# The final norm of the first block moves into the second input projection and into the residual of the last projection

## What was changed

`norm_stage` and the tensor h0 are gone. The second input projection reads x2 itself. It splits x2 with the product of both gains. For the rates it makes two sums over the features: the squares (GpSimd, as before) and the squares weighted with the square of the final norm's gain (VectorE, new). From the first it makes the final norm's rate, from both the second norm's rate, and it spreads both over the partitions; their product is applied at the evictions, and the final norm's rate alone is stored as f_rows. The last projection loads x2 and f_rows, and multiplies each tile of x2 by its gain and by f_rows ahead of the residual addition.

```diff
--- before
+++ after
-def norm_stage(nc, src, dst, gain, eps_col, V, C):
...
-def norm_dense_stage(nc, name, src, w, order, gain, eps_col, V, C, out, make_side):
+def norm_dense_stage(nc, name, src, w, order, gain, eps_col, V, C, out, make_side, inner=None):
...
         spread_ready, rstd_ready = sem("spread_ready"), sem("rstd_ready")
+        gains = V[:, gain:gain + KT]
+        if inner is not None:
+            inner_gain, inner_rows = inner
+            gains = sb("gains", [P, KT])
+            gain_sq, inv_f, inv_sq, mean_2 = sb("gain_sq", [P, KT]), sb("inv_f", [P, DT]), sb("inv_sq", [P, DT]), sb("mean_2", [P, DT])
+            sum_2, rows_f, diag_f = sb("sum_2", [P, SEQ]), sb("rows_f", [P, SEQ]), sb("diag_f", [P, DT, P])
+            gains_ready, sum_2_ready, inv_f_ready, inv_sq_ready, mean_2_ready, diag_f_ready, f_stored = (
+                sem(n) for n in ("gains_ready", "sum_2_ready", "inv_f_ready", "inv_sq_ready", "mean_2_ready", "diag_f_ready", "f_stored"))
         side = make_side(sb, sem, aux, x_raw, sq, sq_sum, acc_free)
         kept = [i for i in range(NT) if side.target(i) is None]
...
             high_part(1)
             for k in range(KT):
                 act.wait_ge(x_loaded[k % 4], 16 * (k // 4 + 1))
-                nc.scalar.activation(x_hi[:, k, :], x_raw[:, k % 4, :], ACT.Copy, scale=V[:, gain + k:gain + k + 1]).then_inc(x_hi_done, 1)
+                if inner is not None and k == 0:
+                    act.wait_ge(gains_ready, 2)
+                nc.scalar.activation(x_hi[:, k, :], x_raw[:, k % 4, :], ACT.Copy, scale=gains[:, k:k + 1]).then_inc(x_hi_done, 1)
                 if k >= 3:
                     act.wait_ge(sum_ready, k - 2)
+                    if inner is not None:
+                        act.wait_ge(sum_2_ready, k - 2)
                 nc.scalar.activation(sq[:, k % 3, :], x_raw[:, k % 4, :], ACT.Square).then_inc(sq_ready, 1)
             high_part(2)
             act.wait_ge(ss_ready, 1)
             nc.scalar.activation(rms[:, :], aux[:, 0, 0:DT], ACT.Sqrt, bias=C[:, eps_col:eps_col + 1], scale=1.0 / DM).then_inc(rms_ready, 1)
+            if inner is not None:
+                act.wait_ge(mean_2_ready, 1)
+                nc.scalar.activation(rms[:, :], mean_2[:, :], ACT.Sqrt, bias=C[:, eps_col:eps_col + 1], scale=1.0 / DM).then_inc(rms_ready, 1)
             act.wait_ge(spread_ready, 1)
             nc.scalar.copy(rstd[:, :], aux[:, 2:4, :].rearrange("p a b -> p (a b)")).then_inc(rstd_ready, 1)
+            if inner is not None:
+                nc.scalar.copy(rows_f[:, :], aux[:, 0:2, :].rearrange("p a b -> p (a b)")).then_inc(rstd_ready, 1)
             side.scalar_first(act)
             for i in range(NT):
                 if i + 3 < NT:
...
                     pe.wait_ge(sum_ready, KT - 1)
                     for t in range(DT):
                         mm = pe.matmul(aux[:, 0, t:t + 1], sq_sum[:, t * P:(t + 1) * P], ones[:, 0:1], start=True, stop=True, skip_group_check=True)
+                    if inner is not None:
+                        pe.wait_ge(sum_2_ready, KT)
+                        for t in range(DT):
+                            mm = pe.matmul(aux[:, 0, DT + t:DT + t + 1], sum_2[:, t * P:(t + 1) * P], ones[:, 0:1], start=True, stop=True,
+                                           skip_group_check=True)
                     mm.then_inc(ss_ready, 1)
                 pe.wait_ge(x_split, k + 1)
...
             pe.wait_ge(diag_ready, 1)
             for h in range(NH):
                 mm = pe.matmul(aux[:, 2 + h, :], ones, diag[:, 4 * h:4 * h + 4, :].rearrange("p a b -> p (a b)"), start=True, stop=True)
+            if inner is not None:
+                pe.wait_ge(diag_f_ready, 1)
+                for h in range(NH):
+                    mm = pe.matmul(aux[:, h, :], ones, diag_f[:, 4 * h:4 * h + 4, :].rearrange("p a b -> p (a b)"), start=True, stop=True)
             mm.then_inc(spread_ready, 1)
-            pe.wait_ge(rstd_ready, 1)
+            pe.wait_ge(rstd_ready, 2 if inner is not None else 1)
             for i in range(NT):
                 if i >= 2:
...
                 nc.vector.tensor_tensor(w_lo[:, j % 3, :], w_raw[:, j % 2, :], w_hi[:, j % 3, :], ALU.subtract).then_inc(w_lo_done, 1)
 
+            if inner is not None:
+                g_f = V[:, inner_gain:inner_gain + KT]
+                nc.vector.tensor_tensor(gains[:, :], V[:, gain:gain + KT], g_f, ALU.mult).then_inc(gains_ready, 1)
+                nc.vector.tensor_tensor(gain_sq[:, :], g_f, g_f, ALU.mult).then_inc(gains_ready, 1)
+                dve.wait_ge(gains_ready, 2)
             low_part(0)
             low_part(1)
             for k in range(KT):
                 dve.wait_ge(x_hi_done, k + 1)
-                nc.vector.scalar_tensor_tensor(out=x_lo[:, k, :], in0=x_raw[:, k % 4, :], scalar=V[:, gain + k:gain + k + 1], in1=x_hi[:, k, :],
+                nc.vector.scalar_tensor_tensor(out=x_lo[:, k, :], in0=x_raw[:, k % 4, :], scalar=gains[:, k:k + 1], in1=x_hi[:, k, :],
                                                op0=ALU.mult, op1=ALU.subtract).then_inc(x_split, 1)
+                if inner is not None:
+                    dve.wait_ge(sq_ready, k + 1)
+                    if k == 0:
+                        ins = nc.vector.tensor_scalar(sum_2[:, :], sq[:, 0, :], gain_sq[:, 0:1], None, ALU.mult)
+                    else:
+                        dve.wait_ge(sum_2_ready, k)
+                        ins = nc.vector.scalar_tensor_tensor(out=sum_2[:, :], in0=sq[:, k % 3, :], scalar=gain_sq[:, k:k + 1], in1=sum_2[:, :],
+                                                             op0=ALU.mult, op1=ALU.add)
+                    ins.then_inc(sum_2_ready, 1)
             low_part(2)
-            dve.wait_ge(rms_ready, 1)
-            nc.vector.reciprocal(inv[:, :], rms[:, :]).then_inc(inv_ready, 1)
+            if inner is not None:
+                dve.wait_ge(rms_ready, 1)
+                nc.vector.reciprocal(inv_f[:, :], rms[:, :]).then_inc(inv_f_ready, 1)
+                dve.wait_ge(inv_f_ready, 1)
+                nc.vector.tensor_tensor(inv_sq[:, :], inv_f[:, :], inv_f[:, :], ALU.mult).then_inc(inv_sq_ready, 1)
+                dve.wait_ge(inv_sq_ready, 1)
+                nc.vector.tensor_tensor(mean_2[:, :], aux[:, 0, DT:2 * DT], inv_sq[:, :], ALU.mult).then_inc(mean_2_ready, 1)
+                nc.vector.tensor_tensor(diag_f[:, :, :], ident.unsqueeze(1).to_broadcast([P, DT, P]),
+                                        inv_f[:, :].unsqueeze(2).to_broadcast([P, DT, P]), ALU.mult).then_inc(diag_f_ready, 1)
+                dve.wait_ge(rms_ready, 2)
+                nc.vector.reciprocal(inv_sq[:, :], rms[:, :]).then_inc(inv_sq_ready, 1)
+                dve.wait_ge(inv_sq_ready, 2)
+                nc.vector.tensor_tensor(inv[:, :], inv_sq[:, :], inv_f[:, :], ALU.mult).then_inc(inv_ready, 1)
+            else:
+                dve.wait_ge(rms_ready, 1)
+                nc.vector.reciprocal(inv[:, :], rms[:, :]).then_inc(inv_ready, 1)
             dve.wait_ge(inv_ready, 1)
             nc.vector.tensor_tensor(diag, ident.unsqueeze(1).to_broadcast([P, DT, P]), inv[:, :].unsqueeze(2).to_broadcast([P, DT, P]),
...
                 nc.gpsimd.tensor_tensor(sq_sum[:, :], sq[:, 0, :] if k == 1 else sq_sum[:, :], sq[:, k % 3, :], ALU.add).then_inc(sum_ready, 1)
+            if inner is not None:
+                pool.wait_ge(rstd_ready, 2)
+                pool.dma_start(inner_rows, rows_f[:, :]).then_inc(f_stored, 16)
             for i in range(NT):
                 if i in kept:
...
             act.dma_start(wg[:, :], router).then_inc(r_loaded, 16)
             act.dma_start(br[:, :], router_b.partition_broadcast(P)).then_inc(bias_loaded, 16)
+            act.dma_start(rows_f[:, :], f_rows).then_inc(rows_loaded, 16)
             high_part(0)
             high_part(1)
...
                         dve.wait_ge(stored[u], 16 * min(i // 2, DT // 2))
                 else:
                     dve.wait_ge(aux_loaded[u], 16 * (i // 2 + 1))
+                    dve.wait_ge(rows_loaded, 16)
+                    stt(out=aux[:, u, :], in0=aux[:, u, :], scalar=V[:, VEC["norm_f"] + n:VEC["norm_f"] + n + 1], in1=rows_f[:, :],
+                        op0=ALU.mult, op1=ALU.mult).then_inc(h0_ready, 1)
+                    dve.wait_ge(h0_ready, n + 1)
                 for h in range(2):
                     hs = slice(h * HALF, (h + 1) * HALF)
...
         @block.gpsimd
         def _(pool):
             def load_aux(i):
-                src = (proj[21 + i] if i < DT else proj[29 + i - DT] if i < 2 * DT else h0[i - 2 * DT])
+                src = (proj[21 + i] if i < DT else proj[29 + i - DT] if i < 2 * DT else x2[i - 2 * DT])
                 pool.dma_start(aux[:, i % 2, :], src).then_inc(aux_loaded[i % 2], 16)
 
...
         dense("up", x1, 8, "w_up", 44, ffn, norm=(VEC["norm2"], eps, DM), mode="ffn")
         dense("down", ffn, 22, "w_down", 8, x2, mode="residual", aux=x1, tokens=HALF)
 
```

(24 more changed lines are left out.)

## The computation

```python
def rmsnorm(x, g):
    xf = x.astype(jnp.float32)
    y = xf * lax.rsqrt(jnp.mean(xf * xf, axis=-1, keepdims=True) + NORM_EPS)
    return y.astype(x.dtype) * g

def first_block(...):
...
        x = x + (jax.nn.silu(a) * b) @ w_ffn_down[l]
    return rmsnorm(x, norm_f_g)

def rmsnorm_2(x, g):
    xf = x.astype(jnp.float32)
    y = xf * lax.rsqrt(jnp.mean(xf * xf, axis=-1, keepdims=True) + EPS)
    return (y * g.astype(jnp.float32)).astype(x.dtype)

def second_block(x, ...):
    h = x
    for l in range(DEPTH):
        u = rmsnorm_2(h, norm1_g[l])
        proj = u @ w_in[l]
...
        merged = jax.nn.sigmoid(g_a) * branch_a + jax.nn.sigmoid(g_b) * branch_b
        h = h + merged @ w_out[l]
        h = h + hier_moe(rmsnorm_2(h, norm2_g[l]), router_wg[l], router_bg[l], router_we[l],
                         router_be[l], exp_w1[l], exp_w3[l], exp_w2[l])
    return h
```

## Baseline

| | before |
|---|---|
| time, median of 3 runs | 3600.62 us (3600.61 to 3602.58) |
| profiled execution, its own time | 3585.2 us |
| profiled execution, span | 3583.3 us |
| TensorE (PE) busy | 3124.6 us, 87% |
| VectorE (DVE) busy | 1539.7 us, 43% |
| ScalarE (ACT) busy | 889.9 us, 25% |
| GpSimd (POOL) busy | 473.4 us, 13% |

### Profiler output for the unedited kernel

The page is one execution under the profiler, slowest core; times in us unless marked ns, Lnnn a source line. Parts: engine busy times, 40 slices in busy tenths (PEclk is TensorE's granted clock), DMA queues, the critical chain, the costliest instruction groups (busy, mean ns, idle before and its releaser), DMA issues. The chain is left out here.

```text
span 3583.3 us, 47692 instructions
## 1 busy us (share of the span) xinstructions
PE 3124.6 (87%) x19758; PEld 2314.4 (65%) x19758; DVE 1539.7 (43%) x2049; ACT 889.9 (25%) x1250; POOL 473.4 (13%) x468
## 2 busy tenths in 40 slices
PE   7999889968999997987699997698879996888786
PEld 6777578856788886766577885566658873333232
DVE  6656335442644444232644454466653423111113
ACT  4333322231211112121333331133343211100000
POOL 2211012210200000000200001243301000111110
PEclk9999679989999998998799999789999997999997
DMA  3332321223222224342422124512026438999998
GB/s 121 119 129 95 113 86 50 74 99 136 87 70 76 70 70 158 142 165 87 164 83 83 71 94 152 182 69 72 37 92 211 172 119 321 423 425 423 424 394 343
DMA packets 148254, 564.52 MB, mean 158 GB/s; under 512 B 20608, under 2 KB 53056, under 8 KB 126952
## 3 DMA queue, kind: packets, MB, share of 16 engines
q1 hardware_dynamic: 103264, 425.74, 31.3%
q0 software_dynamic: 39824, 125.38, 9.3%
q10 hardware_dynamic: 4984, 10.77, 0.8%
HBM read 461.52 MB, written 120.22 MB: 162 GB/s over the span
## 5 line engine op out<-in xcount | busy, mean ns | idle before, releaser
L53 PE MATMUL in_acc<-in_x_hi,in_w_hi 128*128 128x512 f32 x1024 | 411.6, 402 | 43.5 <-DVE in_x_lo L1521 39.6
L55 PE MATMUL in_acc<-in_x_hi,in_w_lo 128*128 128x512 f32 x1024 | 402.3, 393 | 0.0
L54 PE MATMUL in_acc<-in_x_lo,in_w_hi 128*128 128x512 f32 x1024 | 402.2, 393 | 0.0
L53 PE MATMUL up_acc<-up_x_hi,up_w_hi 128*128 128x512 f32 x704 | 275.7, 392 | 16.7 <-DVE up_x_lo L268 14.9
L54 PE MATMUL up_acc<-up_x_lo,up_w_hi 128*128 128x512 f32 x704 | 275.1, 391 | 0.0
L55 PE MATMUL up_acc<-up_x_hi,up_w_lo 128*128 128x512 f32 x704 | 275.0, 391 | 0.0
L53 PEld LDWEIGHTS in_acc<-in_x_hi,in_w_hi 128*128 128x128 f32 x1024 | 194.5, 190 | 94.3 <-issue 48.9
L54 PEld LDWEIGHTS in_acc<-in_x_lo,in_w_hi 128*128 128x128 f32 x1024 | 194.6, 190 | 44.7 <-issue 4.8
L55 PEld LDWEIGHTS in_acc<-in_x_hi,in_w_lo 128*128 128x128 f32 x1024 | 194.3, 190 | 41.1
L53 PE MATMUL down_acc<-down_x_hi,down_w_hi 128*128 128x512 f32 x352 | 140.9, 400 | 40.7 <-DVE down_x_lo L271 30.3
L1453 ACT CAST in_w_hi<-in_w_raw 128x1024 fp32r<-128x1024 f32 x64 | 66.9, 1046 | 399.0 <-PE in_acc L55 373.8
(11 more groups left out here) (608 smaller groups left out, 6120.4 us busy)
## 6 DMA issues: line engine op xcount, KB each, us to landing
wide_b_lo<-in_w SPq DMA_DIRECT2D x24, 2048.0 KB, 40.0
wide_a_lo<-in_ew SPq DMA_DIRECT2D x48, 1024.0 KB, 38.8
wide_a_hi<-in_w SPq DMA_DIRECT2D x24, 2048.0 KB, 35.2
wide_b_hi<-in_w SPq DMA_DIRECT2D x20, 2048.0 KB, 34.6
in_w_raw<-in_w_in SPq DMA_DIRECT2D x64, 512.0 KB, 3.3
up_w_raw<-in_w_up SPq DMA_DIRECT2D x44, 512.0 KB, 3.8
down_w_raw<-in_w_down SPq DMA_DIRECT2D x16, 1408.0 KB, 7.8
wide_w<-in_ew SPq DMA_DIRECT2D x20, 1024.0 KB, 37.9
```

The source lines that it names most:

```text
L53: pe.matmul(out, w_hi, x_hi, start=first, stop=False)
L54: pe.matmul(out, w_hi, x_lo, start=False, stop=False)
L55: return pe.matmul(out, w_lo, x_hi, start=False, stop=last)
```

## Forecast, written ahead of the run

The prediction took the kernel where the change acts to be a serial chain, not a full engine: 39.4 us less 5.6, 4, 1 and 1 leaves about 28 us, so 3572.6 us, range 3565 to 3584.

## Measured

New time over old: 0.9922, so faster.

The changed kernel takes 3574.21 us (median of 5 runs, 3562.30 to 3578.69), against 3601.26 us before (5 runs, 3600.61 to 3605.51): a ratio of 0.9922, 95% interval 0.9903 to 0.9941, or 27.05 us less by the medians.

What follows compares the result with a forecast made beforehand.

Steps and rivals of the forecast that it cites:

- The stage of 39.4 us is removed whole: Norm stage before the second projection: TensorE does almost nothing, no stage overlaps it; removing it saves all 39.4 us.
- VectorE's weighted sums hold up GpSimd's sums: Second projection's head: eight VectorE operations of about 1.3 us beside GpSimd's seven; 4 us taken, 9 if fully stretched.
- Three serial pieces at the rates: Second projection's rates: one-column products 2.40, spreading 2.19 and ScalarE's copy 1.01 us, each done twice: plus 5.6 us.
- The second diagonal and the small VectorE steps: Second projection's rates: about 2.5 us of extra work, mostly hidden behind the twelve products TensorE still has to do.
- A lower clock after the longer waits: An allowance of 1 us for a lower clock after longer waits.
- In the last projection the product with the rates hides; its load costs 1 us: Last projection: 1.3 us per tile on VectorE hides in 3.79 us idle; the 512 KB load at its start costs 1 us.

## Looking back

### Why the prediction was right, and which term was off

The main cause of the measured gain is that a stage of 39.4 us, in which TensorE stood nearly idle and which overlapped with nothing, is gone whole, while what replaces it costs about 13 us by the traces. Put back into the changed kernel with nothing reading its output, the norm stage spanned 39.8 us and the kernel took 3612.4 us, 12.3 us (ratio 1.0033, 1.0016 to 1.0049, so 6 to 18 us) more than the kernel before: that is the price of the additions, timed. The predicted 3572.6 us came out as 3574.21.

- **The stage of 39.4 us is removed whole.** Right. The next stage's first load is issued where the norm stage's was, and no sign was found that the stage had helped what follows: from its first load to the third output tile the new projection took 54.7 us with the norm stage put back in front of it, and 56.5 and 53.9 us in two traces without.
- **VectorE's weighted sums hold up GpSimd's sums: 4 us, or 9 if each of seven stretches GpSimd's period by a whole VectorE operation.** The size was off, and the mechanism was the wrong way round. It cost 7.1 us (41.33 us from the first load to the sums over the partitions, against 34.22), and 6.9 and 6.2 in the two other traces with this head. GpSimd's period did not grow: 3.3 us before and after. The two engines take turns, one VectorE operation to one GpSimd sum, and a VectorE operation that falls on a sum lasts 3.4 us instead of 1.28. With one such operation per tile, as before, both ran in step and VectorE lost nothing that mattered; with two, VectorE needs two turns for most tiles, and becomes the last to finish, 5.9 us after GpSimd. TensorE's first products wait for VectorE's low parts, up to 3.58 us at a time, and so everything behind them is late. With seven of the eight weighted sums left out the stretch was 33.8 us again. With GpSimd's sums moved to VectorE, which then had 23 operations instead of 16, none took over 1.3 us and TensorE went on with the third output tile 6.3 us sooner than in the changed kernel's trace (3.7 and 4.5 sooner than in the two others): it is the alternation, not the amount of VectorE's work. The Trainium skill, "SBUF — State Buffer", section "SBUF: two separate sides", states that VectorE and GpSimd share a pair of ports, that a VectorE operation with two SBUF inputs and a GpSimd operation that reads SBUF exclude each other, and that the one that starts first holds the pair for the whole instruction. The trace agrees: each operation that lasted 3.4 us instead of 1.28 has two such inputs and falls on a GpSimd sum.
- **Three serial pieces at the rates (one-column products, spreading, copy) are done twice: 5.6 us.** Right in kind; 3.5 us in size in the changed kernel's trace (15.13 us against 11.64). The second one-column products added 1.7 us and the second spreading 1.7. The second copy of 1.0 us added nothing to TensorE's wait: TensorE had been waiting for the first eviction there anyway (1.9 us after the spreading before, 2.0 after the change). The second diagonal and the small VectorE steps hid behind the twelve products, as said. The size depends on the granted clock more than on the count of pieces: with the norm stage put back, and with the stored rates loaded later, the addition was 1.9 us, with a granted clock of 1.00 over the one-column products (0.87 in the changed kernel); with the weighted sums left out, and with all sums on VectorE, it was 5.2 us, with 0.51 and 0.55 there.
- **A lower clock after the longer waits: 1 us.** 1.6 us. From the third output tile to the end of the projection it took 413.83 us before and 415.4 in all five kernels with the new head; in the first 9.2 us the granted clock was 0.81 in all five and 1.00 before, which is a part of the stretch at 1.2 GHz instead of 2.4. That a longer wait is the reason is not shown: just before this stretch TensorE had waited 2.0 us in the five and 1.9 us in the kernel before, where the clock stayed up.
- **In the last projection the product with the rates hides; its load costs 1 us.** Right. VectorE's product of 1.28 us lies in its idle time, and from TensorE's first product to the router's logits it is 277.8 us before and after; the load delayed TensorE's start by 1.2 us (13.74 against 12.51), and issued later instead it left 0.4.

The sum with measured terms: 39.4 - 7.1 - 3.5 - 1.6 - 1.2 = 26.0 us, against 27.05 timed, 25.2 between the two traces from the end of the stage that stores x2, and 28 predicted; so the closeness of the total owes something to luck: two terms missed in opposite directions (3.1 too little, 2.1 too much). These are terms of single traces: from the first load to the third output tile the same new head took 10.6, 8.8 and 8.1 us more than the old one in its three traces. The last stage's 1.2 us does not show at the end either, as from its first load on both traces take 920.3 to 920.4 us. Not accounted for is the scatter of code that the change does not touch: two small projections and attention took 483.3 us in the one trace of before and 484.5 to 488.3 in the five others, with no order that follows the edits. Whether the change has a part in that stays open.

### What to carry to other kernels

A short stage between two barriers can be worth its whole span, however little it computes, when its work can ride on the next stage's own passes over the same data, as it was here (39.4 us); count then what is lengthened between the last operand and the first eviction, since that stretch is serial. When work is added to VectorE beside GpSimd, count turns, not microseconds: here an operation with two on-chip inputs waited out a whole GpSimd operation (3.4 us instead of 1.28), so that one per GpSimd operation was free and the second was not. Moving GpSimd's seven adds onto VectorE then made VectorE finish sooner.

### What the hardware showed that was not expected

VectorE finished 23 operations alone in 26.8 us (1701.07 to 1727.84) and 16 operations beside seven GpSimd sums in 33.8 us (1703.27 to 1737.02). GpSimd's sum is stretched as well, it seems: its first one overlaps the end of a VectorE operation by only 0.28 us and takes 2.53, the later ones 3.2 to 3.4, about 2.25 plus a VectorE operation. No run here had GpSimd add with VectorE idle, so this reading is argued and not shown. The Trainium skill, "GPSIMD Engine Reference", section "Elementwise — side-by-side cycle accounting", gives 4497 ns for a two-input add of 2048 float32 per partition, which by half would be 2.25 us for 1024, an estimate from that page.

The granted clock in the same code differed from trace to trace: over the twelve products ahead of the spreading it was 0.50 in the kernel after and 0.62 with the norm stage put back, and the two rows of one-column products took 3.8 us together there, 4.3 in the kernel after and 7.1 with the weighted sums left out, where TensorE had waited 2.5 us just before them. The wait does not explain it alone: in the kernel before TensorE had waited as long, and its one row took 2.40 us at a granted clock of 0.79.
